# VectorE order ahead of the attention, residual and tile order behind the mixture of experts, and ring slots released one by one

**Profiler page.** One profiled execution on the slowest core, in us unless ns is written; L12 is line 12 of the kernel. 1 busy time (PEld: TensorE's weight loads), 2 busy tenths in 40 slices (PEclk: granted clock), 3 DMA queues, 4 the chain that ended last, 5 costly groups with the idle time before them and its releaser, 6 DMA issues.

```text
span 2494.7 us, 26053 instructions
## 1 busy us (share of the span) xinstructions
PE 2325.5 (93%) x10320; PEld 1374.8 (55%) x10320; DVE 1022.3 (41%) x2216; ACT 353.7 (14%) x717; POOL 31.5 (1%) x54
## 2 busy tenths in 40 slices
PE   6999999999899999999998998898899989989986
PEld 5878688458678686467554333333377533333332
DVE  4254656756655567223744111111245621111113
ACT  1211111001121110011442111111100021111111
POOL 0100000001000000000000000000000000000000
PEclk9999999999899999999998999999999989999999
DMA  8644868856257688532046999999874369999996
GB/s 309 253 154 177 305 241 303 306 183 219 85 203 269 229 309 305 202 135 85 31 154 242 423 429 428 428 428 429 341 268 169 118 240 430 428 428 429 428 429 266
DMA packets 160899, 700.96 MB, mean 281 GB/s; under 512 B 6064, under 2 KB 15536, under 8 KB 135216
## 3 DMA queue, kind: packets, MB, share of 16 engines
q1 hardware_dynamic: 158512, 691.42, 70.3%
q0 software_dynamic: 2304, 8.39, 1.0%
HBM read 694.55 MB, written 5.24 MB: 281 GB/s over the span
## 4 chain that ended last, share of the span: by engine, by line
PE 72%; DMA 20%; DVE 5%; ACT 2%; issue 1%; SPq 1%; DVEq 0%; ACTq 0%
PE banks L616 71%; DMA ring<-in_exp_w_down_dram 19%; DVE acc L1788 1%; DMA ring<-in_w_ada_dram 1%; ACT UT L1406 1%; PE banks L749 0%; PE banks L681 0%; DVE acc L1761 0%; ACT arena L1613 0%; SPq L2581 0%; DVE arena L2206 0%; DVE arena L2213 0%; PE banks L1155 0%; DVE X L1863 0%; PE banks L996 0%
## 5 line engine op out<-in xcount | busy, mean ns | idle before, releaser
L616 PE MATMUL banks<-ring,arena 128*64 128x512 f32 (+2 forms) x3776 | 974.8, 592 | 80.8 <-DVE arena L2213 29.1
L616 PE MATMUL banks<-UT,ring 128*128 128x256 f32 (+1 forms) x3568 | 726.1, 363 | 6.0 <-ACT UT L1406 3.0
L616 PEld LDWEIGHTS banks<-ring,arena 128*64 128x64 f32 (+1 forms) x3776 | 360.8, 147 | 659.1 <-issue 617.6
L616 PEld LDWEIGHTS banks<-UT,ring 128*128 128x128 f32 x3568 | 618.7, 192 | 88.1 <-issue 15.3
L1788 DVE SCALAR_TENSOR_TENSOR acc<-ring,cact,acc 128x512 f32<-128x512 f32 x280 | 212.7, 760 | 9.9
L2205 DVE TENSOR_TENSOR arena<-arena,banks 128x512 f32<-128x512 f32 x32 | 34.0, 1062 | 441.1 <-PE banks L616 441.1
L1586 ACT ACTIVATE arena<-banks 128x512 f32<-128x512 f32 (+1 forms) x96 | 65.2, 679 | 798.2 <-PE banks L616 759.1
L616 PE MATMUL banks<-arena 64*128 64x512 f32 (+5 forms) x768 | 151.5, 444 | 5.0 <-ACT arena L1453 2.8
L616 PEld LDWEIGHTS banks<-arena 64*128 64x128 f32 (+2 forms) x768 | 74.0, 176 | 83.7 <-issue 68.6
L2213 DVE TENSOR_TENSOR arena<-banks,acc 128x512 f32<-128x512 f32 x32 | 22.1, 692 | 208.8 <-PE banks L616 208.8
L616 PE MATMUL banks<-ring,XN 128*128 128x512 f32 (+1 forms) x192 | 73.4, 542 | 0.0
(11 more groups left out here) (246 smaller groups left out, 1450.3 us busy)
## 6 DMA issues: line engine op xcount, KB each, us to landing
ring<-in_exp_w_gate_dram SPq DMA_DIRECT2D x64, 2048.0 KB, 22.1
ring<-in_exp_w_up_dram SPq DMA_DIRECT2D x64, 2048.0 KB, 25.2
ring<-in_exp_w_down_dram SPq DMA_DIRECT2D x64, 2048.0 KB, 17.1
ring<-in_w_in_dram SPq DMA_DIRECT2D x26, 2048.0 KB, 14.1
ring<-in_mod_w_dram SPq DMA_DIRECT2D x24, 2048.0 KB, 9.0
ring<-in_w_ada_dram SPq DMA_DIRECT2D x20, 2048.0 KB, 7.8
ring<-in_w_up_dram SPq DMA_DIRECT2D x16, 2048.0 KB, 9.8
ring<-in_w_down_dram SPq DMA_DIRECT2D x16, 2048.0 KB, 8.9
```

The source lines that it names most:

```text
L616: return nc.tensor.matmul(o, lhs, rhs, start=start, stop=stop)
```

**Starting point.**

- median of 3 runs: 2495.14 us (2492.59 to 2495.36)
- the profiled execution: 2496.76 us, span 2494.7 us, granted clock 0.981
- TensorE (PE) busy: 2325.5 us, 93% of the span
- VectorE (DVE) busy: 1022.3 us, 41%
- ScalarE (ACT) busy: 353.7 us, 14%
- chain that ended last: PE 72%, DMA 20% (all but 1% of it the experts' down weights), DVE 5%, ACT 2%

**Computes.**

```python
ALPHA = (2 * DEPTH) ** 0.25                       # DEPTH = 2

def hybrid_layer(x, ...):                         # layers 0 and 1
    ada = (cond_act @ w_ada + b_ada)[:, None, :]
    sh1, sc1, g1, sh2, sc2, g2 = jnp.split(ada, 6, axis=-1)
    u = layer_norm(x) * (1 + sc1) + sh1
    proj = u @ w_in + b_in
    (p_in, c_b, c_c, c_h, mq, mk, mv, fq, fk, fv, f_logit, gate_logit) = split(proj)
    y_conv = short_conv_mixer(c_b, c_c, c_h, conv_w)
    q_m = apply_partial_rotary(to_heads(mq), cos, sin)
    k_m = apply_partial_rotary(to_heads(mk), cos, sin)
    log_f = jax.nn.log_sigmoid(f_logit)           # y_fox uses cumsum(log_f) as a bias
    ...
    x = layer_norm(ALPHA * x + g1 * mixed) * ln1_g + ln1_b
    ...

def second_block(x, ...):                         # layers 2 and 3 (i = 0, 1)
    for i in range(DEPTH):
        h = x * (1 + sc1) + sh1
        y = attention_group_mixer(h, ...) if i == 0 else hyena_mixer(h, ...)
        x = layer_norm_2(ALPHA * x + g1 * y, ln_g[i, 0], ln_b[i, 0])
        f = moe_ffn(x * (1 + sc2) + sh2, ...)     # 16 experts, each token goes to two
        x = layer_norm_2(ALPHA * x + g2 * f, ln_g[i, 1], ln_b[i, 1])

def hyena_mixer(h, w_in, conv_w, ...):
    u = h @ w_in                                  # 1024 x 3072
    u = short convolution of u (3 taps)
    ...
```

**Change tried.**

- In layers 0 and 1 VectorE computes the convolution and the forget gate's running sum ahead of the fourth modulation step and the query of piece 3; the rotations follow, and the fifth modulation step comes behind them.
- In the mixture the four scatter banks start from ALPHA times X, as a product of TensorE with a scaled identity in place of a product with zeros. VectorE's pass that added the residual is gone. The last scatter signals after each tile (two of four banks), and the norm of a tile reads the banks in PSUM.
- Behind the mixture of layer 2 the Hyena block transposes and modulates tile 0 while tile 1 is normalised, and `first_pieces` multiplies its first two weight pieces tile by tile, with products of 128 columns (in layer 1 and in the feed-forward it did so before). The gate's rows come behind these pieces.
- Each ring slot is given free by the last expert's own reader of that slot.
- The path for an uneven routing (`dense`), which is not taken with these inputs, is adapted.

```diff
--- before.py
+++ after.py
@@ -82,7 +82,7 @@
 
 CONST, CONST_W = offsets(
     [("ident", 128), ("ones", 128), ("invf", 1), ("eps", 1), ("eps2", 1), ("tnz", 2), ("perm1", 128), ("perm2", 128), ("cmask", 256), ("wmask", 1024), ("rcnt", 512),
-     ("cos2", 256), ("sin2", 256), ("zt", 256), ("tri", 128), ("iota", 64), ("low4", 16), ("fold", 128)])
+     ("cos2", 256), ("sin2", 256), ("zt", 256), ("tri", 128), ("iota", 64), ("low4", 16), ("alpha", 128), ("fold", 128)])
 CONST_FIRST = CONST["perm1"][0]
 
 
@@ -129,6 +129,7 @@
     put("zt", np.concatenate([tl, np.cos(fr * w), -np.sin(fr * w)], -1).T)
     put("tri", q < k)
     put("fold", (np.arange(P)[:, None] % 32) == (np.arange(P)[None, :] % 32))
+    put("alpha", ALPHA * np.eye(P))
     put("iota", np.tile(np.arange(CAP), (P, 1)))
     put("low4", np.tile(np.tril(np.ones((4, 4)), -1).reshape(1, 16), (P, 1)))
     invf = np.zeros((P, 1))
@@ -431,8 +432,6 @@
         rexp_ready = sem("router_exp_ready")
         select_ready = sem("expert_choice_ready")
         flag_ready = sem("mixture_form_ready")
-        mixture_read = sem("mixture_weights_read")
-        mixture_done = sem("mixture_added")
         onehot_first = sem("first_onehot_ready")
         zeros_ready = sem("zeros_ready")
         moe = {}
@@ -970,7 +969,7 @@
                 pe.wait_ge(zeros_ready, L - 1)
                 for n in range(4):
                     pe.wait_ge(evicted[n], group_uses[n])
-                    mm(banks[:, n, :], SW[:, 0:P], YS, True, False)
+                    mm(banks[:, n, :], C("alpha"), X[:, n // 2, n % 2 * 512:n % 2 * 512 + 512], True, False)
                 g = ("pos", L)
                 bank = take(pe, g)
                 pe.wait_ge(select_ready, L - 1)
@@ -1042,9 +1041,8 @@
                         for n in range(4):
                             t, half = n // 2, slice(n % 2 * CAP, n % 2 * CAP + CAP)
                             x = mm(banks[:, n, :], SW[half, t * P:t * P + P], YS[half, :], False, last)
-                            if last and n == 0:
-                                x.then_inc(mixture_read, 1)
-                        return x
+                            if last and n % 2:
+                                x.then_inc(m["g_sum"], 1)
 
 
                     wait_evicted(pe, ("x0", L))
@@ -1079,7 +1077,7 @@
                                            w[h][:, j, hf * 512:hf * 512 + 512], h + j == 0, h * 4 + j == 7)
                         done(x, "down")
                     evicted_until("down", evictions("down", NE - 1))
-                    scatter(True).then_inc(m["g_sum"], 1)
+                    scatter(True)
 
                 def dense():
                     for n in range(4):
@@ -1314,21 +1312,23 @@
                     release(("wo", 2, hf), ("wo", 2, hf, 1))
 
             def hyena_block():
-                turn(("h", 3), X, x_ready, 2 * 5)
+                turn_tile(("h", 3), X, 0, x_ready, 11)
+                while group_n[0] % BANKS != 4:
+                    group_n[0] += 1
+                first_pieces(("h", 3), "hin", 0, X, x_ready, 12)
                 gate_rows(3, 0)
-                turn_evicted(("h", 3))
-                for j in range(6):
+                for j in range(2, 6):
                     w = wview(("hin", 0, j))
                     for q in range(2):
-                        pair_feature(("hin", j, q), w, q * N, UT)
-                    release(("hin", 0, j), ("hin", j, 1))
+                        pair_feature(("hin", 0, j, q), w, q * N, UT)
+                    release(("hin", 0, j), ("hin", 0, j, 1))
                 hyc = piece(pe, ("hyc", 0, 1))
                 cf, sf, ci, si = (hyc[:, 512 * i:512 * i + 512].rearrange("p (t n) -> p t n", n=N) for i in range(4))
                 for o in range(2):
                     if o == 0:
                         for j in range(2):
                             for q in range(2):
-                                wait_evicted(pe, ("hin", j, q))
+                                wait_evicted(pe, ("hin", 0, j, q))
                     for cg in range(2):
                         if o == 1:
                             pe.wait_ge(z_ready, 4 * cg + 4)
@@ -1683,8 +1683,11 @@
                 mixture_input(2)
 
             def hyena_block():
+                norm_std(0)
                 wait_evicted(act, ("ada", 3, 9, "x"))
-                modulate(("h", 3), UT, 3, 0)
+                modulate_tile(("h", 3), 3, 0, 0, (0, 1))
+                norm_std(1)
+                modulate_tile(("h", 3), 3, 0, 1, (0,))
                 gate_rows(3, 0)
                 for o in range(2):
                     for cg in range(2):
@@ -1700,7 +1703,6 @@
                 block_one(l)
             attention_block()
             mixture(2)
-            norm_std(0, 1)
             hyena_block()
             mixture(3)
             norm_std(0, 1)
@@ -1829,14 +1831,14 @@
 
             norms = [0]
 
-            def half_stats(t, h):
-
-                return V.bn_stats(bn[:, t, h, :], X[:, t, h * 512:h * 512 + 512])
-
-            def stats(t, halves=(0, 1)):
+            def half_stats(t, h, src=None):
+
+                return V.bn_stats(bn[:, t, h, :], X[:, t, h * 512:h * 512 + 512] if src is None else src[h])
+
+            def stats(t, halves=(0, 1), src=None):
 
                 for h in halves:
-                    x = half_stats(t, h)
+                    x = half_stats(t, h, src)
                 link(x)
                 norms[0] += 1
                 V.bn_aggr(mv[:, t, :], bn[:, t, :, :].rearrange("p a b -> p (a b)")).then_inc(var_ready, 1)
@@ -1852,13 +1854,20 @@
                 V.tensor_scalar(dst[:, t, :], X[:, t, :], mv[:, t, 0:1], rstd[:, t:t + 1], ALU.subtract, ALU.mult)\
                     .then_inc(xn_ready, 1)
 
-            def norm_affine(t, k, halves=(0, 1)):
-
-                stats(t, halves)
+            def norm_affine(t, k, halves=(0, 1), src=None):
+
+                stats(t, halves, src)
                 dve.wait_ge(lnrow_loaded, 32 * (k + 1))
                 x = X[:, t, :]
-                link(V.scalar_tensor_tensor(out=x, in0=x, scalar=mv[:, t, 0:1], in1=lnrow[:, 0, :],
-                                            op0=ALU.subtract, op1=ALU.mult))
+                if src is None:
+                    link(V.scalar_tensor_tensor(out=x, in0=x, scalar=mv[:, t, 0:1], in1=lnrow[:, 0, :],
+                                                op0=ALU.subtract, op1=ALU.mult))
+                else:
+                    for h in range(2):
+                        half = slice(h * 512, h * 512 + 512)
+                        y = V.scalar_tensor_tensor(out=x[:, half], in0=src[h], scalar=mv[:, t, 0:1],
+                                                   in1=lnrow[:, 0, half], op0=ALU.subtract, op1=ALU.mult)
+                    link(y)
                 inverse_std(t)
                 V.scalar_tensor_tensor(out=x, in0=x, scalar=rstd[:, t:t + 1], in1=lnrow[:, 1, :],
                                        op0=ALU.mult, op1=ALU.add).then_inc(x_ready, 1)
@@ -2040,10 +2049,6 @@
                 beside("in", l, 1)
                 query(("in", l, 2, 0), PR[:, 8:10], b[:, 8:10])
                 beside("in", l, 2)
-                query(("in", l, 3, 1), PR[:, 12:14], b[:, 14:16])
-                beside("in", l, 3)
-                beside("in", l, 4, flush="last")
-
                 wait_evicted(dve, ("in", l, 0, 1))
                 wait_evicted(dve, ("in", l, 1, 1))
                 link(V.tensor_tensor(tmpV, PR[:, 4:6, :], PR[:, 6:8, :], ALU.mult))
@@ -2059,17 +2064,19 @@
                                                    in1=y, op0=ALU.mult, op1=ALU.add)
                     link(x)
                 V.tensor_tensor(Y[:, 2:4, :], Y[:, 2:4, :], PR[:, 2:4, :], ALU.mult).then_inc(conv_ready, 1)
-                if l == 0:
-                    dve.wait_ge(trig_ready, 1)
-                for n in range(2):
-                    rotate(("rope", l, n), PR[:, 8 + 2 * n:10 + 2 * n, :], trig[:, 0, :], trig[:, 1, :], tmpV, roped)
-
                 dve.wait_ge(softplus_ready, l + 1)
                 link(V.scalar_tensor_tensor(out=fg[0:4, 0, :], in0=fg[0:4, 0, :], scalar=0.0, in1=fg[0:4, 1, :],
                                             op0=ALU.min, op1=ALU.subtract))
                 link(V.memset(fg[0:4, 1, :], 1.0))
                 link(V.tensor_tensor_scan(fg[0:4, 2, :], fg[0:4, 1, :], fg[0:4, 0, :], 0.0, ALU.mult, ALU.add))
                 V.tensor_scalar(fg[0:4, 3, :], fg[0:4, 2, :], -1.0, None, ALU.mult).then_inc(cum_ready, 1)
+                beside("in", l, 3)
+                query(("in", l, 3, 1), PR[:, 12:14], b[:, 14:16])
+                if l == 0:
+                    dve.wait_ge(trig_ready, 1)
+                for n in range(2):
+                    rotate(("rope", l, n), PR[:, 8 + 2 * n:10 + 2 * n, :], trig[:, 0, :], trig[:, 1, :], tmpV, roped)
+                beside("in", l, 4, flush="last")
 
                 dve.wait_ge(pool_ready, l + 1)
                 forget_bias(l)
```

(31 more changed lines are left out.)

**Predicted.** TensorE was taken to bound most of the span, the experts' weights the later part of each mixture. Gains of 11.5 + 7 + 0.5 = 19 us, taken as 18, gave 2477 us, between 2470 and 2484 us.

**After the run.** Run time went down by 0.83%.

The changed kernel takes 2474.68 us in the median (2470.24 to 2475.03), the kernel before 2495.02 us beside it: a ratio of 0.9917, 95% interval 0.9903 to 0.9932, or 20.3 us less. The profiled execution has a span of 2472.9 us, 21.8 us less than before.

A forecast was written before the change was run, and what follows sets the result against it.

The forecast's parts named there:

- The wait of 11.5 us: Layer 1, ahead of the attention: TensorE's wait for the running sum goes, counted whole as 11.5 us less.
- the idle 15.64 us of VectorE: Layer 1, before the query of piece 3: VectorE's idle 15.64 us can take the convolution, sum and one modulation step.
- No gain in layer 0: Layer 0: the chain shows no such wait for the running sum, so nothing was counted.
- The residual in the banks and the scatter by tiles: Behind a mixture: residual pass goes (2.5 us), tile 0 starts after half the scatter (1.0 us); 3.5 us, twice.
- The Hyena block by tiles: Hyena block: TensorE starts about 4 us earlier, but tile 0's modulation is exposed and products double; 0.5 us gain.
- The earlier slots: Behind the last expert: earlier slots gain nothing alone and cost nothing, since loads seem served in order.

**Why the forecast held, and which of its terms were off.**

The forecast was 2477 us with a range of 2470 to 2484 us, and 2474.68 us was measured. The main cause is the one it named first: in layer 1 TensorE no longer waits for the forget gate's running sum. The kernel before with VectorE's new order alone was 14.5 us faster by its ratio of 0.9942 (0.9926 to 0.9959), of the change's 20.3 us, and the stretch from layer 1's projections to the end of its attention fell from 178.5 to 164.3 us, as in the whole change.

- **The wait of 11.5 us was taken as the whole term of layer 1; it was 14.2 us.** The forecast found the idle 15.64 us of VectorE and saw that the convolution, the sum and a modulation step fit there, and that step was right: the small products behind the wait start 11.6 us earlier, counted from the start of layer 1's projections. What it left out is the clock. While TensorE stood, its granted clock fell to 0.50, the level of 1.2 GHz, and stayed there for about ten us of work: the stretch from the small products to the end of the first gated ones took 10.5 us where it takes 7.9 us in the changed kernel, which is the missing 2.6 us. That the clock is a cause was shown by idle products put into the wait in the kernel before: the sum ended no sooner, the granted clock behind it was 0.86 and then 0.80, and the stretch took 175.7 us and not 178.5 us. The Trainium skill, "TensorE: Matmul & The Clock Gate", Part 1 on the clock gate, says that the array's clock is halved when it has not been busy; this trace agrees, with 0.50 in the ten us behind the idle 11.5 us and 0.86 and 0.80 there with the wait filled.
- **No gain in layer 0** was forecast, as the chain showed no wait there; up to layer 1's projections the executions differ by 0.5 us, and five executions with the new order differ there among themselves by more (561.2 to 564.6 us).
- **The residual in the banks and the scatter by tiles, 3.5 us twice, came to 3.1 and 3.4 us.** Behind the last expert of layer 3 the tail from the down products to the last norm's last instruction went from 19.91 to 16.80 us. Behind layer 2's mixture, 3.4 us are seen in the changed kernel with the Hyena block's beginning put back: from the last down products to the transform products behind the block's first matrix it takes 105.7 us, where the kernel before takes 109.1 us. The term was sized well: two of the four scatter products take 1.15 us where all took 2.01 us, and the residual pass with its hand-over, 2.5 us, is gone. The norms, which read PSUM in halves, take 0.3 us more for the two tiles.
- **The Hyena block by tiles was counted as a gain of 0.5 us; it costs 1.1 us.** That step had the wrong sign. With the block's beginning put back the stretch behind layer 2's mixture takes 105.7 us, with the tiles 106.8 us; these are single executions, and four executions of the code before differ there among themselves by 0.6 us. The weight products do start earlier, by 5.4 us, but they start on a slow clock: TensorE has been idle through tile 0's norm, and the first 96 half products take 13.90 us where 10.8 us is their time at the rate of the later ones, at the full clock. With idle products ahead of the transposes, which brought the clock up, the same 96 took 11.2 us. The rest goes to the half products themselves, 256 at about 0.113 us (18.03 us for 160) in place of 128 at 0.217 us, about 1.1 us, and to tile 1's transposes and the gate's rows, which now come behind the start (some 2.6 us). Tile 1 gains nothing either: ScalarE computes its standard deviation behind tile 0's modulation, and VectorE waits 2.19 us for it.
- **The earlier slots were to gain nothing alone and cost nothing.** They cost nothing: the last expert's down weights came after 21.59 us although three Hyena loads were issued before they landed. Together with the tiles they spare TensorE a wait: with all slots free at once it waits 2.79 us for the first Hyena piece. But the stretch is only 0.6 us longer then, no more than executions of the code before differ by there, so a gain is not shown.

So the terms were forecast as 11.5, 7 and 0.5 us, 19 us in all, and measured as 14.2, 6.5 and -1.1 us, 19.6 us: the clock behind the wait gave more than was counted, and the tiles on a slow clock took part of it back. That the sum came out so near is partly luck, as a miss of 2.7 us and misses of 0.5 and 1.6 us the other way nearly cancel. The 0.7 us between these 19.6 us and the 20.3 us of the medians is less than executions of the same code differ by.

**What to carry to other kernels.**

When a bounding engine stands still, price the wait and the work behind it: here an 11.5 us wait of TensorE cost 14.2 us, because the work behind it ran on the lower clock. Starting that engine early on smaller pieces after an idle stretch may bring nothing: in this kernel the early pieces ran on the slow clock that the transposes and the gate's rows would have absorbed, and the start by tiles cost 1.1 us. Before moving work on a second engine, look for its idle time just ahead of the point that the first one waits for, and order it by what is waited for, as with the 15.64 us of VectorE here.

**What the runs showed of the hardware.**

- Behind the experts' loop and its branch TensorE's first product started late though it waits for nothing in the program: 4.32 us behind the scatter, with "issue" as the reason, where idle products had been put there. In the changed kernel the transposes of tile 0 start 4.52 us behind the scatter, 0.82 us after the tile was ready, which fits this. With the slots free at once, where the Hyena loads are issued only with the scatter, the transposes started 3.75 us behind the scatter, just as tile 0 was ready; so the time is not always as long. What TensorE does in it is open. The Trainium skill, "Runtime: NRT & Kernel Launch", Instruction fetch mechanics, says that a taken branch to code outside the fetched blocks has to bring it in by DMA first; the instruction queue does move packets in this stretch, but no run here separates that from other causes.
- The granted clock also fell with TensorE counted as busy: in the changed kernel it was 0.72 from 631 to 637 us, right behind the forget gate's products of four rows and with no idle time ahead of them, and the first gated products (sixteen records) took 5.41 us there where the next sixteen took 3.72 us. So some 1.7 us are still lost there in the changed kernel. The small products alone do not bring it about: behind 12.75 us of idle products and then the same small products, the first gated ones took 3.72 us at a clock of 1.00. What does bring it about was not tried.
